# The order of TensorE's work within an attention iteration: projection matmul and turned rows before the next pair's scores

**Profile.** The page is one execution under the profiler, slowest core; times in us unless marked ns, Lnnn a source line. Parts: engine busy times, 40 slices in busy tenths (PEclk is TensorE's granted clock), DMA queues, the critical chain, the costliest instruction groups (busy, mean ns, idle before and its releaser), DMA issues. The chain is left out here.

```text
span 1012.1 us, 16180 instructions
## 1 busy us (share of the span) xinstructions
PE 949.5 (94%) x6087; PEld 481.9 (48%) x6087; DVE 376.5 (37%) x1087; ACT 317.4 (31%) x937; POOL 89.2 (9%) x72
## 2 busy tenths in 40 slices
PE   6999999999989999999999998898999999898994
PEld 3454554455466545555555554667444333332331
DVE  0342234323366365555645554575331111110110
ACT  1211222122346465555655555410111111110110
POOL 1000000000030000000000000001122222221111
PEclk9999999999999799999999999999999999998998
DMA  8500111011056010101101041395499999999972
GB/s 345 215 23 37 41 41 41 0 41 41 11 234 221 1 41 23 64 6 59 40 25 63 1 188 63 141 419 209 153 342 384 376 392 395 391 391 374 371 260 42
DMA packets 34439, 164.64 MB, mean 163 GB/s; under 512 B 7808, under 2 KB 9888, under 8 KB 20928
## 3 DMA queue, kind: packets, MB, share of 16 engines
q1 hardware_dynamic: 24192, 134.92, 33.6%
q0 software_dynamic: 6912, 17.32, 6.9%
q10 hardware_dynamic: 3264, 11.44, 2.8%
HBM read 147.10 MB, written 24.41 MB: 169 GB/s over the span
## 5 line engine op out<-in xcount | busy, mean ns | idle before, releaser
L1364 PE MATMUL ps<-arena 128*128 128x512 f32 (+1 forms) x640 | 251.2, 552 | 9.7 <-DMA arena<-in_w_in 9.7
L1364 PEld LDWEIGHTS ps<-arena 128*128 128x128 f32 x640 | 121.0, 190 | 134.7 <-issue 128.9
L1692 PE MATMUL ps<-arena 128*32 128x512 f32 x1536 | 173.1, 601 | 9.2 <-DMA arena<-in_wexp 8.3
L1564 PE MATMUL ps<-arena 128*128 128x512 f32 x224 | 115.1, 607 | 0.4 <-DVE arena L1070 0.4
L808 ACT ACTIVATE arena<-arena 128x256 f32<-128x256 f32 (+6 forms) x144 | 83.7, 582 | 92.5 <-DVE arena L1106 91.2
L1692 PEld LDWEIGHTS ps<-arena 128*32 128x32 f32 x1536 | 50.4, 110 | 114.0 <-issue 110.1
L1106 DVE CUSTOM_DVE_ANT_0 arena<-ps,arena 128x256 f32<-128x256 f32 (+6 forms) x144 | 78.0, 543 | 33.1 <-PE ps L1451 32.8
L1710 PE MATMUL ps<-arena 128*32 128x512 f32 x768 | 87.2, 592 | 0.6 <-ACT arena L923 0.6
L1466 PE MATMUL ps<-arena 128*128 128x128 f32 (+1 forms) x400 | 72.2, 286 | 5.3 <-ACT arena L847 1.6
L1024 DVE COPY arena<-ps 128x128 f32<-128x128 f32 (+2 forms) x144 | 53.1, 369 | 59.0 <-PE ps L1466 58.8
L1300 DVE SCALAR_TENSOR_TENSOR arena<-ps,arena 128x256 f32<-128x256 f32 x24 | 11.6, 485 | 168.4 <-ACT arena L915 168.4
(11 more groups left out here) (170 smaller groups left out, 888.8 us busy)
## 6 DMA issues: line engine op xcount, KB each, us to landing
arena<-in_wexp SPq DMA_DIRECT2D x96, 1024.0 KB, 21.7
arena<-in_x SPq DMA_DIRECT2D x18, 512.0 KB, 4.5
arena<-in_w_in ACTq DMA_DIRECT2D x3, 2048.0 KB, 23.3
arena<-in_xT SPq DMA_DIRECT2D x9, 512.0 KB, 3.6
arena<-in_w_out SPq DMA_DIRECT2D x1, 4096.0 KB, 13.9
out_y<-arena SPq DMA_DIRECT2D x8, 512.0 KB, 2.6
h_rows<-arena SPq DMA_DIRECT2D x8, 512.0 KB, 3.2
arena<-in_bias SPq DMA_DIRECT2D x1, 2560.0 KB, 9.1
```

The costliest lines, as they stand in the source:

```text
L1364: ins = mm(bank(Z_BANK[c], 0, CHUNK[c]), xt[:, j, k, :], w_in[:, a:a + CHUNK[c]], start=(k == 0), stop=(k == KD - 1))
L1564: ins = mm(bank(6), turned[t % 2][:, c], w_out[:, c, 512 * n:512 * n + 512], start=(c == 0), stop=(c == KD - 1))
L1692: ins = mm(bank(s % 2)[u:u + UNIT], xgt[:, s % 2, k, u:u + UNIT], ring[expert_of(s, q) % RING][:, k * 512:(k + 1) * 512], start=(k == 0), ...
```

**Old kernel.**

| What | Value |
|---|---|
| Time, median of 3 runs | 1012.08 us (1010.57 to 1012.91) |
| Profiled execution, its own time | 1013.96 us |
| Profiled execution, span of the trace | 1012.1 us |
| TensorE matmuls busy | 949.5 us, 94% of the span |
| VectorE busy | 376.5 us, 37% |
| ScalarE busy | 317.4 us, 31% |
| Scores, L1451 | 384 records, 62.5 us |
| Output projection, L1564 | 224 records, 115.1 us, 607 ns each |

**Computes.**

```python
def _attend(q, k, v, q_pos, k_pos, n_prev, sinks, rel_bias):
    ...
    s = jnp.einsum('nqjgd,nsjd->njgqs', qg, k, preferred_element_type=jnp.float32) * (d ** -0.5)
    ...
    s = jnp.where(valid, s, MASK_VALUE)
    ...
    o = jnp.einsum('njgqs,nsjd->nqjgd', p, v.astype(jnp.float32))
...
    x = x + jnp.einsum('nle,ed->nld', jnp.concatenate([oa, ob], axis=-1), w_out)
    return x + _hier_moe(_rmsnorm(x, norm2), w_rg, b_rg, w_re, b_re, w_gate, w_up, w_down)
```

**Patch.** In each of the 75 iterations TensorE issues the even projection piece first, then the turned rows, and then the scores of pair v + 1. Before, the scores came first, then the turned rows, then the piece. No instruction is added or taken away, and the loops of the other engines keep their order.

```diff
                 transpose_probs(2 * v - 2)
+                pieces(pe_pieces, 2 * v)
+                turn_rows(v)
                 scores(v + 1)
-                turn_rows(v)
-                pieces(pe_pieces, 2 * v)
                 pair_back(v - 3)
                 rows_turned(v)
                 transpose_probs(2 * v - 1)
                 pieces(pe_pieces, 2 * v + 1)
                 values(v - 2)
```

**Forecast.** The prediction took TensorE to bound the attention, so only its waits could change. It put 2 us off and 5.5 us on (about 4.5 and 1), about 3.5 us slower: 1015.5 us, with a range of 1011 to 1020.

**Outcome.** Change in run time: +0.74%.

| | before | after |
|---|---|---|
| Time, median (runs of this comparison) | 1012.5 us (4) | 1019.5 us (4; 1018.82 to 1023.07) |
| Ratio, 95% interval | | 1.0074 (1.0052 to 1.0096) |
| Profiled execution, its own time, and its span | 1013.96, 1012.1 us | 1023.07, 1021.3 us |
| TensorE, VectorE, ScalarE busy | 949.5, 376.5, 317.4 us | 952.2, 374.2, 315.1 us |

What follows compares the result with a forecast made beforehand.

Steps and rivals of the forecast that it cites:

- TensorE bounds the attention and only its waits can change: Attention: TensorE is busy 38.16 of 40 us and its work is unchanged; its listed waits come to about 12 us.
- the residual add, now behind the biasing, would hold up the router and the logits: Residual add on VectorE ends about 0.35 us later against TensorE's next work; 12 to 14 places add about 4.5 us.
- the biasing of before: VectorE before the change: the biasing (0.48 us) was said to run while TensorE did the piece.
- a term put at nothing without a reason: the norm: VectorE's loop behind the biasing: the prediction prices the residual add there and gives the norm no size.
- 2 us would come off the waits of the turned rows: Turned rows waiting for ScalarE to empty bank 5, 3.7 and 2.9 us: a piece of about 1 us partly fills this.
- The caveat that ScalarE would be a little late: Turned-row waits: ScalarE itself will run a little later, named beside the 2 us taken off, with no size of its own.
- late exponentials behind wide scores would cost 1 us at some 16 places: ScalarE's copy of the odd probabilities comes within 0.1 us of TensorE's need, some 16 iterations: 1 us more.
- The sum of 3.5 us slower: Whole kernel: 2 us off and 5.5 us on, about 3.5 us slower, 1015.5 us.
- The strongest way to the other side: VectorE's lateness stays within the pipeline's lead of a pair, the 6.6 us of turned-row waits largely go: about 1007.5 us.

**Why the prediction came out right in direction and short in size.**

The main cause of the measured 7 us (1012.5 to 1019.5 us) is the order of VectorE's queue. TensorE now makes the scores about one piece later, VectorE still biases them first, and the residual add and the norm stand behind that biasing although their own inputs are ready. TensorE needs what follows from them in the same iteration. With TensorE's new order kept and VectorE's residual add and norm put ahead of the biasing, the kernel took 1007.06 us, 0.58% under the kernel before; that swap of VectorE's order in the kernel before cost 0.45% instead, so it is no gain of its own. This shows the order to be the cause, but not of how much, for the swap also removed waits that the kernel before had. The share is read from the traces: of 7.1 us, 5.6 lie behind the norm, at the router and at the logits, and went with the swap. Another 1.25 us, behind the squares that ScalarE takes of a finished tile, and 0.7 us at one router piece that the change itself moved ahead, stayed in the kernel with both orders turned.

- That TensorE bounds the attention and only its waits can change held. From the first projection piece to the end of the last full tile TensorE's busy time went from 266.9 to 267.9 us and its idle time from 12.1 to 18.3 us.
- That the residual add, now behind the biasing, would hold up the router and the logits, at 12 to 14 places of 0.35 us, together 4.5 us: the mechanism was right and the size a little too large. Such waits rose from 0.55 to 0.80 us and from 0.50 to 0.73 us, by about 0.25 us each, and in sum from 5.4 to 8.7 us. In one case the piece had ended at 453.10 us (452.08 + 1.02), and the add began at 455.14 us, as the biasing ended. That VectorE's queue is strictly first in, first out is also what the Trainium skill states (PSUM — Partial Sum Buffer, section "Engine vs sequencer instructions"); the trace agrees, with these 2.04 us in which an add whose input was ready stood behind an operation that had begun only at 454.73 us. One row was misread: the biasing of before did not run beside the piece but had ended at 452.06 us, 0.5 us before the piece began. It was out of the add's way all the same.
- The step that failed most is a term put at nothing without a reason: the norm, in VectorE's loop at the same place as the residual add. It takes 1.28 us and follows a wide biasing of 0.83 us, so the copy of the odd probabilities behind both came too late for TensorE; that wait went from 0.7 to 4.0 us in all, and 3.0 us of the stage's growth lie there. With the norm alone put ahead the time was 1015.24 us, about 4 of the 7 us less, and the stage gave back 2.8 us. The timeline that the prediction was read from holds such a norm, but of what stands behind the biasing the prediction priced only the residual add.
- That 2 us would come off the waits of the turned rows was wrong. A piece of 1 us does fill more than narrow scores of 0.7 us, and three waits shrank from 0.52 to about 0.31 us; but others grew from about 0.6 to 0.70 us and the longest from 2.2 to 3.1 us. Their sum was 6.6 us before and after. The caveat that ScalarE would be a little late stood in the prediction; it was worth the whole term.
- That late exponentials behind wide scores would cost 1 us at some 16 places was about the right size at other places: the 1.25 us behind the squares. The wait behind wide scores itself is large only once VectorE's own lateness is away: ten waits, 5.0 us, in the kernel with both engines reordered.
- The sum of 3.5 us slower stood against 7.0 measured: 1019.5 us is 0.5 us inside the upper end of the range, 1011 to 1020. The missing 3 us of the norm and the 2 us of the turned rows that did not come make 5 us; 1.2 us of too large a price for the residual lie on the other side, and the rest is small. That the range held is in part luck, since these errors went against each other.
- The strongest way to the other side, lateness that stays within the pipeline's lead, did not come about. The lead of a pair covers the scores themselves, but not the other work that VectorE does behind them in the same iteration. A rival that the prediction did not name, that the turned rows moved between piece and scores make the loss, was ruled out: with the new order only in iterations without turned rows the kernel took 1020.01 us, with it only in those with them 1014.05 us.

**What to carry to other kernels.**

Where several engines run loops of fixed order, an operation moved on one engine moves, on every engine that reads its result, all that is queued behind that reader: before moving it, list what stands behind each reader in that iteration, with lengths, and not only the waits that the profile already shows. Try the order on producer and reader together; here the change cost 0.74% on TensorE alone, 0.45% on VectorE alone, and gained 0.58% on both. A group whose idle time before it falls to zero, while the group ahead of it in the queue idles more, was the sign in the profile here.

**What the runs showed of the hardware.**

Where the attention begins, TensorE has gaps, and what clock it gets there differs from profile to profile by more than some of the effects above. Windows of 4 us of the kernel before (the clock granted is the third number from the right, full is 1.00):

```profile
326.00:330.00 4.00, 1.88 (x12) 1.13 (x13) 2.03 (x6) 2.85 (x12) 0.00 (x0) 0.93 0.00 0
330.00:334.00 4.00, 4.00 (x20) 2.66 (x20) 1.12 (x5) 1.66 (x7) 0.00 (x0) 0.50 0.00 0
334.00:338.00 4.00, 3.52 (x18) 2.16 (x17) 1.62 (x8) 1.69 (x6) 0.00 (x0) 0.50 0.01 2
```

And of the kernel with TensorE's old order and VectorE's new one, where TensorE issues the same instructions in the same order:

```profile
326.00:330.00 4.00, 2.47 (x19) 1.55 (x21) 2.15 (x7) 2.83 (x12) 0.00 (x0) 1.00 0.00 0
330.00:334.00 4.00, 3.42 (x33) 2.24 (x27) 2.06 (x11) 2.43 (x10) 0.00 (x0) 1.00 0.00 2
334.00:338.00 4.00, 4.00 (x25) 2.15 (x23) 2.20 (x11) 1.99 (x8) 0.00 (x0) 1.00 0.00 0
```

At the lower level, 1.2 GHz, TensorE did 38 matmul records from 330 to 338 us, at the full one, 2.4 GHz, 58. Up to iteration 14 the second profile is ahead by 4.0 us for this (from the first turn-back, 302.70 and 302.10 us, to the twelfth, 341.10 and 336.52 us), though VectorE's order differs and could have a part in it. The changed kernel and that with the norm alone put ahead, which also differ on VectorE only, show the same: 38.6 us at a clock of 0.50 from 330 to 338 us, against 34.4 us at 1.00. This is why the stage was measured from iteration 14 on. At the end of the attention the granted clock fell too, behind the longest wait for the turned rows, and the length of that wait did not settle how far. Behind 3.1 us it was 0.50 from 632 to 638 us in the changed kernel, but 0.57 and 0.58, from 626 to 630 us only, with the norm alone put ahead. Behind 2.2 us it was 0.60 and 0.55 from 626 to 630 us in the kernel before, but 0.50 from 630 to 636 us in the changed kernel with its old order at the end.
